# A ten-place weight ring in a two-layer decoder kernel with product-key experts

### Which function is being tuned?

```python
def _hgrn2(h, w_in, lb, norm_w, w_o):
    q, f, i, g = jnp.split(h @ w_in, 4, axis=-1)
    fg = lb + (1 - lb) * sigmoid(f);  k = 1 - fg;  q = silu(q)
    ...                       # state = state * dec + k'v, o = q state + masked (q k') v, by chunks of 32
    return (rmsnorm(o) * norm_w * silu(g)) @ w_o

def _peer(h, w_pq, sub_keys, u_tab, v_tab):
    q = (h @ w_pq).reshape(T, 8, 2, 128)
    s = jnp.einsum('thcd,hckd->thck', q, sub_keys)
    ...                       # top 16 of each half, top 16 of the 256 sums: idx, gate = softmax
    a = jnp.einsum('td,thkd->thk', x, u_tab[idx])
    return jnp.einsum('thk,thkd->td', gate * gelu(a), v_tab[idx])

for l in range(2):
    mix = _hgrn2(...) if l == 0 else _swa_sink(h, k_sh, v_sh, ...)
    h = _layernorm(ALPHA * h + mix, ...)
    h = _layernorm(ALPHA * h + _peer(h, ...), ...)
    if l == 0:
        k_sh, v_sh = _shared_kv(h, w_kv, cos, sin)
```

### What does the change do?

The ring has ten places. To make room for two more (8 KB a partition each), tiles are laid over others that are dead at that time: `sq` over `kT`, `o_row` over `decT`, `att` and `oT` into the room of the split tiles (`w_hi`, `xT_hi`, `xT_lo`), `kT2`, `logit`, `prob` over `v_rows`, `pT_b` over `cand`, `aoT` over `cand_cut`, `q1_t` over `kv_b`. `att` is cleared after the I units are done instead of at the start. Six query units instead of four are loaded ahead of the keys, and the KV units are loaded right behind the other query units, without the wait for all queries to be done.

```diff
-RING = 8
+RING = 10
...
-            [("xT_t", [P, DC, SEQ], F32), ("fT", [P, HEADS, SEQ], F32), ("kT", [P, HEADS, SEQ], F32),
-             ("decT", [P, HEADS, SEQ], F32), ("qT", [P, HEADS, WIN], F32), ("gT", [P, HEADS, WIN], F32),
+            [("xT_t", [P, DC, SEQ], F32), ("fT", [P, HEADS, SEQ], F32), [[("kT", [P, HEADS, SEQ], F32)], [("sq", [P, D], F32)]],
+             [[("decT", [P, HEADS, SEQ], F32)], [("o_row", [P, 2, D], F32)]], ("qT", [P, HEADS, WIN], F32), ("gT", [P, HEADS, WIN], F32),
...
-              [("kl_row", [P, 2, D], F32), ("state", [P, 5, D], F32), ("sq", [P, D], F32),
-               ("o_row", [P, 2, D], F32)]],
-             ("att", [P, HEADS, WIN], F32), ("o_rms", [P, 2, HEADS], F32),
-             ("past", [P, HEADS], F32), ("oT", [P, HEADS, WIN], F32), ("first", [P, SEQ], F32), ("tmp", [P, SEQ], F32),
+              [("kl_row", [P, 2, D], F32), ("state", [P, 5, D], F32), ("oT", [P, HEADS, WIN], F32),
+               ("att", [P, HEADS, WIN], F32)]],
+             ("o_rms", [P, 2, HEADS], F32),
+             ("past", [P, HEADS], F32), ("first", [P, SEQ], F32), ("tmp", [P, SEQ], F32),
...
-             ("v_rows", [P, ROWS, D], F32), ("sc", [P, 5, 4, NKEYS], F32), ("cut", [P, 4, NKEYS], F32),
+             [[("v_rows", [P, ROWS, D], F32)],
+              [("kT2", [P, KVH, WIN], F32), ("logit", [P, KVH, WIN], F32), ("prob", [P, KVH, WIN], F32)]], ("sc", [P, 5, 4, NKEYS], F32), ("cut", [P, 4, NKEYS], F32),
...
-            for u in range(U_PQ0, U_PQ0 + 4):
+            for u in range(U_PQ0, U_PQ0 + 6):
                 load(u)
             sp.wait_ge(o_ready, HEADS // 2)
             sp.dma_start(B.keys_t[:], keys[0]).then_inc(keys_in, 16)
-            for u in range(U_PQ0 + 4, U_KV):
+            for u in range(U_PQ0 + 6, U_WQ):
                 load(u)
 
             sp.wait_ge(row_ready, 2)
...
             sp.wait_ge(unit_done, U_KV)
-            for u in range(U_KV, U_WQ):
-                load(u)
...
-            pool.memset(B.att[:], 0.0).then_inc(consts, 1)
+            pool.engine_nop().then_inc(consts, 1)
+
+
+            pool.wait_ge(unit_done, U_I + 4)
+            pool.memset(B.att[:], 0.0).then_inc(att_clear, 1)
...
+            dve.wait_ge(att_clear, 1)
             dve.wait_ge(att_raw, 1)
             dve.copy_predicated(
```

More of the change, by code:

```diff
@@ L132, in lay @@
                         if isinstance(e, list):
-                            size += lay(inner, f"{name}_part", e)
+                            size += lay(inner, f"{name}_{e[0][0][0]}", e)
                         else:
@@ L183, in build @@
             [("hT", [P, DC, WIN], F32), ("keys_t", [P, NHC, NKEYS], F32), ("u_rows", [P, ROWS, D], F32),
-             ("v_rows", [P, ROWS, D], F32), ("sc", [P, 5, 4, NKEYS], F32), ("cut", [P, 4, NKEYS], F32),
+             [[("v_rows", [P, ROWS, D], F32)],
+              [("kT2", [P, KVH, WIN], F32), ("logit", [P, KVH, WIN], F32), ("prob", [P, KVH, WIN], F32)]], ("sc", [P, 5, 4, NKEYS], F32), ("cut", [P, 4, NKEYS], F32),
              ("val", [P, 4, TOPK], F32), ("ix_u", [P, 4, TOPK], U32), ("ix", [P, 4, TOPK], F32),
-             ("cand", [P, 2, TOPK * TOPK], F32), ("cand_cut", [P, 2, TOPK * TOPK], F32),
+             [[("cand", [P, 2, TOPK * TOPK], F32)], [("pT_b", [P, KVH, P], F32)]],
+             [[("cand_cut", [P, 2, TOPK * TOPK], F32)], [("aoT", [P, DC, OWN], F32)]],
              ("top_s", [P, 2, TOPK], F32), ("top_j", [P, 2, TOPK], U32), ("j_int", [P, 2, SLOTS], U32),
@@ L191, in build @@
              ("gelu", [P, UNITS, SLOTS], F32), ("weight", [P, ROWS, P], F32), ("kv_a", [P, 2 * KV], F32),
-             ("kT2", [P, KVH, WIN], F32), ("rt", [P, 4, KVH, HALF], F32), ("logit", [P, KVH, WIN], F32),
-             ("prob", [P, KVH, WIN], F32), ("rmax", [P, KVH], F32), ("nmax", [P, KVH], F32),
+             ("rt", [P, 4, KVH, HALF], F32), ("rmax", [P, KVH], F32), ("nmax", [P, KVH], F32),
              ("rsum", [P, KVH], F32), ("sexp", [P, KVH], F32)],
@@ L198, in build @@
             "queries", [("q_t", [P, NHC, WIN], F32)],
-            [("kv_b", [P, 2 * KV], F32), ("kv_sum", [P, 2 * KV], F32), ("q_row", [P, QUART], F32),
+            [[[("kv_b", [P, 2 * KV], F32)], [("q1_t", [P, NHC, OWN], F32)]],
+             ("kv_sum", [P, 2 * KV], F32), ("q_row", [P, QUART], F32),
              ("q4T", [P, KVH, GRP, OWN], F32), ("pT_a", [P, KVH, P], F32), ("q1_row", [P, 512], F32)])
-        pT_b = sb("pT_b", [P, KVH, P])
-        aoT = sb("aoT", [P, DC, OWN])
-        q1_t = sb("q1_t", [P, NHC, OWN])
+        pT_b, aoT, q1_t = B.pT_b, B.aoT, C.q1_t
         ps = ctx.enter_context(nc.psum_tensor("ps", [P, 8, 512], F32))
@@ L223, in build @@
         dve_own, pool_own = sem("dve_own"), sem("pool_own")
-        consts, folds = sem("consts"), sem("folds")
+        consts, folds, att_clear = sem("consts"), sem("folds"), sem("att_clear")
         lb_shift, lb_exp, angles, tables = sem("lb_shift"), sem("lb_exp"), sem("angles"), sem("tables")
```

### What did one profiled run look like?

One profiled execution on the slowest core, in us unless ns is written; L12 is line 12 of the kernel. 1 busy time (PEld: TensorE's weight loads), 2 busy tenths in 40 slices (PEclk: granted clock), 3 DMA queues, 4 the chain that ended last, 5 costly groups with the idle time before them and its releaser, 6 DMA issues.

```text
span 889.2 us, 7698 instructions; the slowest of 8 cores (865.5 to 889.2 us)
## 1 busy us (share of the span) xinstructions
PE 574.0 (65%) x2634; PEld 305.5 (34%) x2634; DVE 501.2 (56%) x1324; ACT 98.9 (11%) x215; POOL 373.2 (42%) x415
## 2 busy tenths in 40 slices
PE   6989997569879687756757756665336357412234
PEld 4978956435434343312222222221003123100000
DVE  1997436676645775446764667545744321573454
ACT  2431121011000010000100001000100021100000
POOL 4000000545645654654555646555562200066660
PEclk9999998779979897898898989787556566855555
DMA  8985337789999999999999999999997999099994
GB/s 282 345 272 191 118 113 248 205 261 311 320 307 320 324 327 331 313 331 323 316 317 303 329 325 304 332 331 323 336 325 251 302 329 359 27 322 331 327 340 195
DMA packets 64614, 257.17 MB, mean 289 GB/s; under 512 B 7312, under 2 KB 7456, under 8 KB 58560
## 3 DMA queue, kind: packets, MB, share of 16 engines
q0 software_dynamic: 55648, 202.02, 69.1%
q1 hardware_dynamic: 8928, 54.66, 18.1%
HBM read 256.52 MB, written 0.13 MB: 289 GB/s over the span
## 4 chain that ended last, share of the span: by engine, by line
DMA 33%; PE 27%; DVE 12%; POOL 12%; issue 9%; another core or an unknown queue 6%; ACT 2%; SPq 1%; POOLq 0%; DVEq 0%
DMA u_rows<-u_dram,expert 19%; DMA v_rows<-v_dram,expert 12%; PE ps L714 10%; POOL v_rows L371 6%; POOL u_rows L371 6%; PE ps L416 3%; PE ps L429 3%; DMA raw<-stream_dram 2%; PE ps L663 2%; DVE tmp L1062 2%; DVE u_rows L1316 1%; PE ps L481 1%; PE ps L610 1%; PE ps L817 1%
## 5 line engine op out<-in xcount | busy, mean ns | idle before, releaser
L714 PE MATMUL ps<-v_rows,weight 128*128 128x512 f32 x512 | 275.5, 688 | 130.6 <-DMA v_rows<-v_dram,expert 53.8
L1316 DVE SCALAR_TENSOR_TENSOR u_rows<-u_rows,ps 128x1024 f32<-128x1024 f32 x192 | 232.9, 1220 | 224.4 <-DMA u_rows<-u_dram,expert 168.6
L371 POOL DMA_INDIRECT u_rows<-u_dram,expert x192 | 182.1, 948 | 302.0 <-DVE expert L1293 225.3
L371 POOL DMA_INDIRECT v_rows<-v_dram,expert x192 | 181.7, 947 | 193.6 <-PE ps L714 92.3
L714 PEld LDWEIGHTS ps<-v_rows,weight 128*128 128x128 f32 x512 | 107.0, 220 | 292.5 <-issue 181.5
L718 PE MATMUL ps<-v_rows,weight 128*32 128x256 f32 x512 | 63.1, 600 | 133.1 <-DVE weight L1329 76.8
L718 PEld LDWEIGHTS ps<-v_rows,weight 128*32 128x32 f32 x512 | 14.1, 137 | 181.5 <-DMA v_rows<-v_dram,expert 108.4
L937 ACT ACTIVATE gelu<-dot 128x2 f32<-128x2 f32 x96 | 19.5, 205 | 491.4 <-DVE u_rows L1316 329.3
L416 PE MATMUL ps<-xT_t,raw 128*128 128x160 f32 (+1 forms) x288 | 44.6, 316 | 1.5 <-DMA raw<-stream_dram 1.5
L416 PEld LDWEIGHTS ps<-xT_t,raw 128*128 128x128 f32 x288 | 42.6, 196 | 3.1 <-DMA raw<-stream_dram 1.9
L1329 DVE TENSOR_SCALAR weight<-ident,gelu,gate 128x128 f32<-128x128 f32 x128 | 39.4, 360 | 0.0
(11 more groups left out here) (283 smaller groups left out, 568.4 us busy)
## 6 DMA issues: line engine op xcount, KB each, us to landing
raw<-stream_dram SPq DMA_DIRECT2D x45, 1024.0 KB, 12.6
u_rows<-u_dram,expert POOLq DMA_INDIRECT x192
v_rows<-v_dram,expert POOLq DMA_INDIRECT x192
ln_par<-ln_dram SPq DMA_DIRECT2D x4, 512.0 KB, 7.9
keys_t<-keys_dram SPq DMA_DIRECT2D x2, 1024.0 KB, 14.7
xT_t<-xT_dram SPq DMA_DIRECT2D x4, 256.0 KB, 7.0
raw<-stream_dram SPq DMA_DIRECT2D x2, 512.0 KB, 7.0
ln_par_b<-ln_b_dram SPq DMA_DIRECT2D x4, 256.0 KB, 8.6
```

The costliest lines, as they stand in the source:

```text
L371: pool.indirect_dma_start(to[:, n % ROWS, :], None, table, bass.IndirectOffsetOnAxis(ap=B.expert[:, u, k:k + 1], axis=0)).then_inc(arrived ...
L714: last = pe.matmul(acc[:, f], B.weight[:, n % ROWS, :], row[:, f], start=first, stop=end, skip_group_check=True)
L1316: dve.scalar_tensor_tensor(r, r, 1.0, h, ALU.mult, ALU.mult, accum_out=B.dot[:, u, k:k + 1]).then_inc(dots, 1)
```

### How fast was the old version?

| | |
|---|---|
| time, median of 3 (lowest to highest) | 890.94 us (886.22 to 893.63) |
| profiled execution: its time, span of its slowest core | 891.03 us, 889.2 us |
| spans of the eight cores | 865.5 to 889.2 us |
| PE busy | 574.0 us (65%) |
| VectorE busy | 501.2 us (56%) |
| GpSimd busy | 373.2 us (42%) |
| DMA | 257.17 MB, mean 289 GB/s |
| gathers (queue q0) | 202.02 MB, 69.1% of the 16 engines' span |
| other loads (queue q1) | 54.66 MB, 18.1% |

### What was predicted before the run?

The prediction took DMA engines to bound the gather stage, and TensorE and VectorE handing over work the recurrent stage. The gathers get back 6.4 us, layer 1 under 1 us, nothing else counts: 884.5 us, range 878 to 891.5.

### Faster or slower?

The kernel now needs 0.65% less time.

| | before | after |
|---|---|---|
| time, median of 20 executions each | 890.33 us | 886.14 us |
| ratio to before, with 95% interval | 1 | 0.9935 (0.9908 to 0.9962) |
| profiled execution: its time, span of its slowest core | 891.03 us, 889.2 us | 886.79 us, 885.1 us |

The ratio is 0.65% of 890 us, 5.8 us less; the interval reaches from 3.4 to 8.2 us. On a second chip, where the kernel before took 897.01 us, the kernel after took 889.15 us, ratio 0.9901 (0.9864 to 0.9938). Both intervals hold the 6.4 us of the prediction.

The account below looks back on a forecast made before the run.

Parts of the forecast that it names:

- The gather stage is bound by DMA bandwidth, so a byte taken out gives its time back: Gathers of expert rows, about 180 to 660 us: DMA engines are the bound, busy 0.97 at 321 GB/s from 260 to 500 us.
- The size, 2.10 MB at 329 GB/s = 6.4 us: Gather stage: both KV units, 2.10 MB of plain loads from 330 to 350 us, leave it; gathers get back 6.4 us.
- The bytes go into idle time ahead of the gathers, which still begin near 160 us: Recurrent stage: units 24, 25 move to about 106, 117 us, KV units near 134 us; the burst stays four units long.
- That nothing else in the change lies on the path: Whole kernel: beyond the 6.4 us no other part of the change matters; the layer 1 burst gains under 1 us.
- the later clearing of `att`: Recurrent stage: takes 1.16 us on idle GpSimd after the unit ending at 82 us; first reader starts at 87.1 us.
- under 1 us for the burst of loads in layer 1: After 701 us: eight loads start as one burst instead of six and two, gaining under 1 us.
- no wait of TensorE for weight loads from 640 to 780 us: Around the eight loads after 701 us: TensorE shows no wait for them, so their single burst gains under 1 us.
- The rival, gathers paced by the turnaround of their buffers: Gather stage: nothing comes back, two earlier units delay two readers about a microsecond each; 893 us; no separate chance given.

### Why was the prediction right?

The main cause of the measured outcome: 2.10 MB of KV weights no longer share the DMA engines with the gathers of layer 0, in the one long stage that these engines bound. With nothing but those two loads put back, and ten places, new layout and all the rest kept, the kernel took 897.72 us beside 897.84 us before the change, ratio 1.0005 (0.9976 to 1.0034), against 0.9935 (0.9908 to 0.9962) for the whole change. The whole change was not measured beside this run but in other executions, each time with the kernel before beside it. In one such set, where the kernel before took 897.01 us, the mean over cores and executions fell from 887.6 to 881.4 us; with the two loads put back that mean was 888.3 beside 888.1 us.

- **The gather stage is bound by DMA bandwidth, so a byte taken out gives its time back.** Right. The engines were busy 0.97 at 321 GB/s from 260 to 500 us before, and 0.98 at 323 GB/s after; in the 20 us in which the KV units had landed, the gathers moved 6.61 MB instead of 4.47 MB, and from 260 to 500 us a core issued 149.8 gathers of 0.52 MB instead of 146.0, in the mean of the eight. Eight loads of 1 MB more in this stage brought the time to 917.0 us, and set against the run with the KV units put back that is 3.07 us for each megabyte (about 2.4 to 3.8). The Trainium skill, HBM Reference, section Specifications (TRN2), gives about 358 GB/s as the share of one core when both cores of a memory domain stream; by that as an estimate the 2.10 MB would be 5.9 us. The traces show 319 to 339 GB/s in the full stretches quoted here, somewhat below that, and the measured rate decides.
- **The size, 2.10 MB at 329 GB/s = 6.4 us.** Right within what can be measured: 5.8 us (3.4 to 8.2) on one chip, 8.9 us (5.6 to 12.2) by the ratio 0.9901 (0.9864 to 0.9938) on another.
- **The bytes go into idle time ahead of the gathers, which still begin near 160 us.** Right as far as the traces tell: on the slowest core of the profile no plain load goes out between 150 and 692 us any more, and the first gather begins at 162.3 us in the mean of the cores, against 161.2 us before, where single cores differ by more than that. What made room is a shift by two units: units 24 and 25 went out ahead of the keys, at 110 and 120 us on that core (106 and 117 us were forecast), into DMA time that had been 0.4 to 0.5 busy, and units 26 to 29 took the place of 24 to 27 behind them, from 138 us on (134 us forecast; 133 to 142 us on the eight cores). As many bytes more, in the same stage (the keys loaded three times), left the output projection as long as it was, its first unit done 13.18 us after the first load of the keys, and most of the gain as well, ratio 0.9945 (0.9919 to 0.997) beside 0.9901 (0.9864 to 0.9938) without them. The mean over cores and executions was 881.2 us with them and 881.4 us without; a cost of up to about 2.4 us in that mean isn't excluded.
- **That nothing else in the change lies on the path.** Right within what can be measured on the slowest core: with the KV units put back the ratio was 1.0005, and its interval leaves up to 3 us to either side. The forecast named the later clearing of `att` and under 1 us for the burst of loads in layer 1. The clearing of `att` ended 3.8 us before its first reader, and in layer 1 the loads begin as one burst of eight within 5.44 us instead of 17.66 us. The forecast saw no wait of TensorE for weight loads from 640 to 780 us; on the slowest core there is none after either, but on three of the other seven TensorE now waits 1.9 to 3.4 us for them, so that the part in layer 1 is, if anything, a small cost and not a small gain.
- **The rival, gathers paced by the turnaround of their buffers, so that nothing comes back and the kernel takes 893 us.** It didn't happen. Under that rival eight more loads of 1 MB would have slipped into gaps; instead the time rose to 917.0 us, and in 15 us of the time in which they ran the DMA engines were busy 0.99 and VectorE worked only 1.23 us.
- **It is not the moment of the two loads.** With eight places, and the same two loads at 202 and 224 us instead of 332 us, still among the gathers, the ratio was 1.0007 (0.999 to 1.0024), though the mean over cores was 2.1 us less, which is open. So, with the units in this order, the deeper ring is what the gain needs: with eight places the KV units can't go out until queries that run beside the gathers have freed theirs.

### What carries over to other kernels?

Where the DMA engines are full, price a load by its bytes over the measured rate of that stage, here about 3.1 us per megabyte, and where they are idle ahead of that stage, price it at nothing until the stretch fills (here a cost of up to about 2.4 us for 2.10 MB stays possible). A deeper ring is worth what it lets you take out of the full stage: here 2 of 46 units, though it cost a new layout of SBUF; moving the loads within the full stage gained nothing on the slowest core. Before building such a change, count the bytes by queue in a stretch of the bound stage: what isn't the stage's own work is the most that can be gained.

### What did the runs show of the hardware that was not expected?

- Two kinds of DMA traffic mixed in the full stage didn't lower the total rate: 329 GB/s with 2.10 MB of plain loads among the gathers, 330 GB/s with gathers alone, 333 GB/s with 6.08 of 13.33 MB as plain loads. The gathers lose the bytes of the loads, and nothing on top can be measured.
- A burst of eight loads holds the gathers back sharply for its duration, 7.23 MB in 40 us against 6.61 MB in 20 us, and VectorE works 1.23 of 15 us; yet the end comes only by the bytes later.
- The same program on the eight cores of one execution takes 521.6 to 541.6 us for the same gather stage. These 20 us are nearly four times what the change is worth, so that its effect on the stage is seen only in means over cores or over many executions.
